# A hybrid decoder trunk on one core: GpSimd's weight sums made at other places around the output projection

## What was changed

GpSimd makes the sums for the first chunk of w_o as soon as its weights are in, those for the second when attention has been read (`o_ready`), and those for the third as before; the two `WS` buffers are exchanged. VectorE makes its sums for the first chunk before the loop over tiles, not behind tile 6. TensorE waits for the merged tiles one by one in the first two block products. GpSimd's sums for the up projection, and its products of the old convolution taps, wait for earlier chunks. SyncE waits for the stores of the result, not GpSimd.

```diff
@@ SyncE
                 sp.dma_start(y_rows[:, :, c0:c1], xrows[:, 0:2, c0:c1]).then_inc(y_out, 16)
+            sp.wait_ge(y_out, 64)
@@ GpSimd
                     for i in range(OUT_PAIRS):
                         m = L * NCH + OUT_AT[L] + i
+                        if i == 1:
+                            pool.wait_ge(o_ready, L * 5 + 5)
                         pool.wait_ge(weights_in[m % SLOTS], slot_count(m))
-                        pool.wait_ge(weights_used, SLOTS + m)
-                        w, out = out_weights(L, i), WS[:, i % 2]
+                        if i == 2:
+                            pool.wait_ge(weights_used, SLOTS + m)
+                        w, out = out_weights(L, i), WS[:, 1 - i % 2]
                         pool.tensor_tensor(out[:, 2], w[1, 1], w[2, 1], ALU.subtract).then_inc(o_diff_ready, 1)
                         pool.tensor_tensor(out[:, 0], w[2, 1], w[2, 2], ALU.add).then_inc(o_sum_ready, 1)
...
                     m = L * NCH + UP_AT[L] + PLAIN_UP
                     pool.wait_ge(weights_in[m % SLOTS], slot_count(m))
-                    pool.wait_ge(weights_used, SLOTS + m - 1)
+                    pool.wait_ge(weights_used, SLOTS + L * NCH + OUT_AT[L] + 3)
                     w, out = up_weights(L, PLAIN_UP), WS[:, PLAIN_UP % 2]
                     pool.tensor_tensor(out[:, 2], w[1, 1], w[2, 1], ALU.subtract).then_inc(w_diff_ready, 1)
                     pool.tensor_tensor(out[:, 0], w[2, 1], w[2, 2], ALU.add).then_inc(w_sum_ready, 1)
+                    pool.wait_ge(weights_used, SLOTS + L * NCH + OUT_AT[L] + OUT_PAIRS + 1)
                     tap = [cvT[:, 16 + j, :].unsqueeze(1).broadcast_to([P, NB, KF]) for j in range(2)]
                     pool.tensor_tensor(old_taps, cvT[:, 0:16:2, :], tap[0], ALU.mult)
...
-                pool.wait_ge(y_out, 64)
@@ TensorE
-                pe.wait_ge(merged, L * KD + KD)
                 for i in range(OUT_PAIRS):
                     next_chunk()
-                    w, s = out_weights(L, i), WS[:, i % 2]
+                    w, s = out_weights(L, i), WS[:, 1 - i % 2]
                     done = L * OUT_PAIRS + i + 1
                     bank = dve_bank()
-                    product(bank[:, 0:HT], w[1, 1], x_quarter(sg[:, 0], 1, 1))
-                    product(bank[:, HT:2 * HT], w[1, 2], x_quarter(sg[:, 0], 2, 1))
+                    if i == 0:
+                        for k in range(PAIRS):
+                            for j in (1, 2):
+                                pe.wait_ge(merged, L * KD + 2 * k + j)
+                                ins = pe.matmul(bank[:, HT * (j - 1):HT * j], w[1, j][:, k, :], x_quarter(sg[:, 0], j, 1)[:, k, :],
+                                                start=(k == 0 and j == 1), stop=(k == PAIRS - 1), skip_group_check=True)
+                                if k == 0 and j == 1:
+                                    ins.then_inc(weights_used, 1)
+                        fresh_taken()
+                    else:
+                        product(bank[:, 0:HT], w[1, 1], x_quarter(sg[:, 0], 1, 1))
+                        product(bank[:, HT:2 * HT], w[1, 2], x_quarter(sg[:, 0], 2, 1))
@@ VectorE
                 def more_out_sums(i):
...
-                    w, out = out_weights(L, i), WS[:, i % 2]
+                    w, out = out_weights(L, i), WS[:, 1 - i % 2]
...
                 def merge(o):
...
-                    if o == 6:
-                        more_out_sums(0)
-
+
+                more_out_sums(0)
                 for o in range(KD):
```

More of the change, by code:

```diff
@@ L879, in mm, with fresh_taken @@
                     return ins
-                program(L, act_bank, dve_bank, next_chunk, mm)
+                def fresh_taken():
+                    fresh[0] = False
+                program(L, act_bank, dve_bank, next_chunk, mm, fresh_taken)
                 return n_a[0], n_v[0], chunk[0]
@@ L926, in direct, with prologue @@
                 last.then_inc(dve_ready, 1)
-            def prologue(L, act_bank, dve_bank, next_chunk, mm):
+            def prologue(L, act_bank, dve_bank, next_chunk, mm, fresh_taken):
                 def zeros(n):
@@ L950, in prologue, with layer @@
                 params_turned(0, dve_bank)
-            def layer(L, act_bank, dve_bank, next_chunk, mm):
+            def layer(L, act_bank, dve_bank, next_chunk, mm, fresh_taken):
                 def cache_rows(j):
@@ L1570, in layer, with epilogue @@
                     columns(256, 2, xn, KD, act_bank, act_ready, 2 if i == 0 and L + 1 < DEPTH else None)
-            def epilogue(L, act_bank, dve_bank, next_chunk, mm):
+            def epilogue(L, act_bank, dve_bank, next_chunk, mm, fresh_taken):
                 for j, (claim, ready) in enumerate(((act_bank, act_ready), (dve_bank, dve_ready))):
```

## The computation

```python
def block(h, ...):
    z = rmsnorm(h, g_attn) @ w_in            # q, k, v, gates, S5 input
    ...                                      # sparse attention -> o, S5 -> y
    a_out = o.reshape(B, T, Q_W) @ w_a
    b_out = (yg @ w_glu1) * jax.nn.sigmoid(yg @ w_glu2)
    h = h + (jax.nn.sigmoid(ga) * a_out + jax.nn.sigmoid(gb) * b_out) @ w_o
    up = rmsnorm(h, g_ffn) @ w_up
    gp, val = jnp.split(up, 2, axis=-1)
    ...                                      # depthwise conv over gp
    h = h + (jax.nn.gelu(conv) * val) @ w_down
    h = h + jax.nn.sigmoid(rmsnorm(h, g_ple) @ w_ple_gate) * (p_l @ w_ple)
```

## Baseline

| | before |
|---|---|
| median of 3 runs | 1074.48 us (1071.97 to 1083.49) |
| profiled execution, span | 1069.9 us |
| granted TensorE clock, mean | 0.998 |
| busy: TensorE | 1040.7 us, 97% |
| busy: VectorE | 753.7 us, 70% |
| busy: ScalarE | 323.4 us, 30% |
| busy: GpSimd | 236.1 us, 22% |
| chain that ended last: TensorE | 84% |
| chain that ended last: VectorE | 10% |

### One profiled run, no edit

One profiled execution on the slowest core, in us unless ns is written; L12 is line 12 of the kernel. 1 busy time (PEld: TensorE's weight loads), 2 busy tenths in 40 slices (PEclk: granted clock), 3 DMA queues, 4 the chain that ended last, 5 costly groups with the idle time before them and its releaser, 6 DMA issues.

```text
span 1069.9 us, 21424 instructions
## 1 busy us (share of the span) xinstructions
PE 1040.7 (97%) x8275; PEld 924.0 (86%) x8275; DVE 753.7 (70%) x1711; ACT 323.4 (30%) x1021; POOL 236.1 (22%) x384
## 2 busy tenths in 40 slices
PE   8999899999999999999999999999999999999996
PEld 6888787778899999999888778877788999999995
DVE  5999824656788887896644868267487888885673
ACT  5445523450221122111245363255212111110021
POOL 5854410102251111100332534010022111120000
PEclk9999999999999999999999999999999999999999
DMA  9745662523585565444556447426245655544431
GB/s 236 223 120 139 189 204 93 169 90 119 157 192 158 164 170 165 153 154 132 173 145 179 115 135 235 141 76 183 93 144 148 168 158 159 170 162 153 147 123 42
DMA packets 218262, 162.57 MB, mean 152 GB/s; under 512 B 25408, under 2 KB 212254, under 8 KB 218080
## 3 DMA queue, kind: packets, MB, share of 16 engines
q1 hardware_dynamic: 208928, 145.72, 46.4%
q0 software_dynamic: 4480, 13.27, 4.4%
q10 hardware_dynamic: 4752, 2.20, 0.8%
HBM read 157.94 MB, written 7.58 MB: 155 GB/s over the span
## 4 chain that ended last, share of the span: by engine, by line
PE 84%; DVE 10%; issue 2%; ACT 1%; DMA 1%; SPq 1%; DVEq 0%; ACTq 0%
PE bank_dve L874 35%; PE bank_act L874 26%; PE bank_dve L1453 13%; DVE kT L2250 2%; PE bank_dve L1250 1%; PE bank_act L1326 1%; PE bank_o L1341 1%; DVE pcw L2257 1%; DVE Sf L2239 1%; PE bank_o L1293 1%; DVE vpast L2253 1%; DVE vpast L2247 1%; DVE Sf L2254 1%; DVE sg L2483 1%; PE bank_act L1117 1%
## 5 line engine op out<-in xcount | busy, mean ns | idle before, releaser
L874 PE MATMUL bank_act<-xn,ring 128*128 128x264 f32 x720 | 164.8, 387 | 0.9 <-ACT kall L1601 0.9
L874 PEld LDWEIGHTS bank_act<-xn,ring 128*128 128x128 f32 x720 | 135.1, 190 | 26.8 <-issue 4.8
L874 PE MATMUL bank_dve<-sg,vpast 128*128 128x132 f32 x1056 | 129.3, 278 | 0.0
L874 PEld LDWEIGHTS bank_dve<-sg,vpast 128*128 128x128 f32 x1056 | 122.5, 190 | 1.6 <-DVE R L2600 0.4
L874 PE MATMUL bank_dve<-xn,ring 128*128 128x132 f32 (+1 forms) x768 | 97.7, 281 | 0.0
L874 PEld LDWEIGHTS bank_dve<-xn,ring 128*128 128x128 f32 x768 | 92.8, 190 | 1.6
L874 PE MATMUL bank_dve<-sg,ring 128*128 128x132 f32 (+1 forms) x496 | 71.2, 291 | 2.7 <-DVE sg L2483 2.7
L874 PEld LDWEIGHTS bank_dve<-sg,ring 128*128 128x128 f32 x496 | 64.3, 190 | 4.9 <-DVE sg L2483 2.9
L874 PE MATMUL bank_act<-uT,ring 128*128 128x264 f32 x272 | 64.9, 391 | 0.0
L874 PEld LDWEIGHTS bank_act<-uT,ring 128*128 128x128 f32 x272 | 50.4, 190 | 12.3 <-issue 3.0
L874 PE MATMUL bank_act<-ring,xn 128*128 128x256 f32 (+1 forms) x256 | 60.5, 389 | 0.0
(11 more groups left out here) (517 smaller groups left out, 2144.8 us busy)
## 6 DMA issues: line engine op xcount, KB each, us to landing
ring<-in_w_up_dram SPq DMA_DIRECT2D x88, 512.0 KB, 5.1
ring<-in_w_in_dram SPq DMA_DIRECT2D x28, 1024.0 KB, 5.8
ring<-in_w_down_dram SPq DMA_DIRECT2D x16, 1024.0 KB, 5.2
ring<-in_w_glu_dram SPq DMA_DIRECT2D x16, 512.0 KB, 4.3
ring<-in_w_o_dram SPq DMA_DIRECT2D x8, 1024.0 KB, 5.3
ring<-in_w_ple_gate_dram SPq DMA_DIRECT2D x8, 1024.0 KB, 5.2
ring<-in_w_down_dram SPq DMA_DIRECT2D x8, 768.0 KB, 4.4
PT<-in_cache_cmp_dram SPq DMA_DIRECT2D x64, 64.0 KB, 2.5
```

The lines of the kernel that those rows point to most:

```text
L874: ins = pe.matmul(out, lhsT, rhs, start=(k == 0), stop=(k == nk - 1))
```

## On the chip

The edit saved 0.88% of the run time.

The changed kernel takes 1067.53 us (median of 16 runs, 1064.40 to 1072.51) against 1074.87 us for the kernel before (16 runs, 1071.97 to 1084.19). The ratio is 0.9912, with a 95% interval from 0.9891 to 0.9932: the change saves some 9.5 us, between 7.3 and 11.7.

A forecast was written before the change was run, and what follows sets the result against it. The prediction took TensorE, busy for 97% of the span, to bound the kernel. Its terms, 2.6 + 1.5 - 0.6 = 3.5 us saved, left 1071.0 us as the likeliest time, with a range from 1066.0 to 1074.5 us.

The forecast's parts named there:

- the term put at nothing: At the kernel's close, SyncE's wait for the result's stores was counted as nothing, since the stores must land either way.
- The first wait: Output projection: TensorE's wait for the last merged tile; earlier VectorE sums were to save 1.3 us a layer, 2.6 us in all.
- The second wait: Ahead of the norm: TensorE's wait for the summed squares; making GpSimd's sums some 7 us earlier was to save 1.5 us.
- The charge of 0.6 us: Attention heads: GpSimd's first pair of sums, moved there, would slow VectorE and cost 0.3 us a layer, 0.6 us.

## Afterwards

### Why the prediction was right in direction and too small

The main cause of the gain is the close of the kernel: GpSimd's drain, 5.46 us, used to run after the wait for the last stores, with every other engine already drained, and now runs unseen under the last products. The prediction put the move of that wait from GpSimd to SyncE at nothing, because "the stores must land either way". This is the step that failed: the term put at nothing was worth 5.5 us, as the span from the issue of the last store to the end fell from 8.2 to 2.7 us. The stores do have to land, 2.2 us after the last was issued, but what follows the wait on the engine that waits counts too. With this wait alone moved to SyncE, the kernel took 0.9941 of the time before; with the wait left on GpSimd and only its drain left out, 0.9941 as well; with the wait left on GpSimd and all the rest of the change made, 0.9962. The row of the drain stood in the trace of the kernel before; the prediction didn't look behind the last computation, although the span ran 8.2 us past the issue of the last store there.

For the Trainium skill (Perfetto Trace Analysis, "Per-engine timelines"), the profiled bar of an instruction of the sequencer such as a drain covers its execution, and not the wait for a semaphore ahead of it. The run without the drain agrees: the end shrank by 5.4 us with the instruction, although the wait stayed.

The first wait, TensorE's for the last merged tile ahead of the output projection, was read and sized rightly: 1.3 us a layer were expected, and the 1.36 us of idle time went whole. The layer gained 1.8 us, because something came with it that wasn't counted: the stretch from the start of the output projection to the first product that needs the norm of the up projection shrank from 35.20 us (259.71 to 294.91) to 34.85 us (266.64 to 301.49). Of that, 0.26 us is the third block product, which waited for a sum of quarters that took 1.25 us beside GpSimd's sums, and takes 0.29 us now; the other 0.1 us was not traced to a row. No run separates TensorE's waits tile by tile from the earlier sums; as the last merged tile ended at 266.69 us and TensorE was free at 266.70 us, the rows leave those waits little to add.

The second wait, TensorE's for the summed squares ahead of the norm, was counted at 1.5 us over the two layers and gave nothing. The wait went, and a wait of 2.0 us for the norm itself took its place, since ScalarE's copy of the up projection's first product, its table load and root, and then VectorE's reciprocal, end as late as before. With GpSimd's sums for the up projection put back beside the squares, the stretch from the product with w_a to the block products of the up projection took 54.29 us, and with them moved 54.30 us. Here the step that failed was to take a listed wait for a gain without asking what would end last once it was gone.

The charge of 0.6 us for GpSimd's sums in the attention heads was not met either: that stage took 57.87 us before and 57.86 us after. VectorE was held there, as expected (an operation of 128x512 took 1.73 us at 232.52 us, beside a sum of GpSimd's, and one of the same line 0.69 us at 228.62 us), but TensorE did not come to wait for it. The terms as measured are thus 3.6 us in the layers, where 2.6 us were expected for the first wait, nothing for the second wait, nothing for the heads and 5.5 us at the end. That is 9.1 us in all, against 3.5 us predicted and some 9.5 us timed, with an interval from 7.3 to 11.7 us.

That VectorE's operations are held by GpSimd's, on which the prediction built, shows in the rows of the kernel before: the same operation, ahead of the norm, took 1.35 us beside a sum of GpSimd's and 0.36 us without. For the Trainium skill (SBUF — State Buffer, "SBUF: two separate sides") the two engines share a pair of ports, which the one that starts first holds for its whole instruction while the other is blocked; of VectorE's operations this takes in those with two inputs in SBUF, against one of GpSimd's that reads SBUF. The trace agrees: VectorE's last sum of quarters, which has two such inputs, began at 260.56 us and ended at 261.81 us, behind GpSimd's operation, which began at 260.35 us and ended at 261.65 us.

### What to carry to other kernels

Read the end of the trace like any stage: see what runs between the last store's landing and the last instruction, and on which engine. Give the last wait to an engine that has little to do after it, and let an engine with a long drain, here GpSimd, come to its end early. Before a wait in the list is counted as a gain, look for the chain that would end next: here a table load, a root and a reciprocal stood right behind the squares.

### What the runs showed of the hardware

GpSimd's drain at the close took 5456 ns behind the last wait, in both kernels that had it there, and 6618 to 6638 ns when it ran under the last products; SyncE's took 7 to 117 ns, ScalarE's 234 to 255 ns, VectorE's 730 to 732 ns, TensorE's 1122 to 1123 ns. What GpSimd does in that time, and whether it depends on the DMAs that it had issued, was not tried.

The granted clock also fell where nothing was changed. In the profile after it was 0.50 from 119 to 125 us, which is 1.2 GHz, and 1.00 from 126 to 150 us, which is 2.4 GHz; from 114 to 118 us, where TensorE waited for a cache to load, it had been busy for 2.36 of 4 us. The profile before has the same gap, with TensorE busy for 2.12 of 4 us from 112 to 116 us, and kept 1.00 up to 150 us. What makes the difference was not tried. Over 25 executions of the kernel before, the mean clock went from 0.987, in one of 1083.74 us, to 0.998, in one of 1071.14 us. A mean also counts time without work: at the close of the profile before the clock was 0.50 from 1066 us on, where TensorE had nothing left to do.
